# Issuing one of an expert's three weight pairs from ACT's DMA queue instead of SP's

**Profiler page.** One profiled execution on the slowest core, in us unless ns is written; L12 is line 12 of the kernel. 1 busy time (PEld: TensorE's weight loads), 2 busy tenths in 40 slices (PEclk: granted clock), 3 DMA queues, 4 the chain that ended last, 5 costly groups with the idle time before them and its releaser, 6 DMA issues.

```text
span 1083.0 us, 12658 instructions
## 1 busy us (share of the span) xinstructions
PE 1031.8 (95%) x5097; PEld 411.4 (38%) x5097; DVE 223.4 (21%) x637; ACT 154.9 (14%) x388; POOL 20.6 (2%) x49
## 2 busy tenths in 40 slices
PE   7899999999999999999999999999999999998996
PEld 5686654333333333333333333333333333332332
DVE  3344433111111111111111111111112101111112
ACT  2323332011100001111111111111101000111102
POOL 4001000000000000000000000000000000000000
PEclk9999999999999999999999999999999999999999
DMA  9972469999999999999999999999999999999993
GB/s 280 318 306 78 156 222 374 427 418 427 427 429 435 430 429 433 430 429 433 433 431 427 438 432 426 437 432 428 432 434 430 427 436 429 428 433 430 425 424 140
DMA packets 34282, 423.33 MB, mean 391 GB/s; under 512 B 7986, under 2 KB 12130, under 8 KB 18244
## 3 DMA queue, kind: packets, MB, share of 16 engines
q1 hardware_dynamic: 34100, 422.37, 93.2%
q10 hardware_dynamic: 144, 0.39, 0.1%
HBM read 421.70 MB, written 1.05 MB: 390 GB/s over the span
## 4 chain that ended last, share of the span: by engine, by line
PE 81%; DMA 14%; DVE 3%; ACT 1%; issue 1%; DVEq 0%; SPq 0%
PE ps L1103 34%; PE ps L1134 18%; DMA ring<-in_w_up_dram 14%; PE ps L1146 5%; PE ps L1059 4%; PE ps L892 4%; PE ps L970 3%; PE ps L1084 2%; PE ps L899 2%; PE ps L921 1%; DVE work L1582 1%; PE ps L1074 1%; DVE work L1626 1%; PE ps L1114 1%; PE ps L996 1%; PE ps L1008 1%
## 5 line engine op out<-in xcount | busy, mean ns | idle before, releaser
L1103 PE MATMUL ps<-ring,work 128*64 128x512 f32 x2048 | 451.6, 598 | 8.9 <-DMA ring<-in_w_up_dram 8.8
L1103 PEld LDWEIGHTS ps<-ring,work 128*64 128x64 f32 x2048 | 144.4, 138 | 313.3 <-issue 297.2
L1134 PE MATMUL ps<-ring,work 128*64 128x512 f32 x1008 | 223.3, 595 | 21.1 <-DVE work L1626 21.1
L1591 DVE TENSOR_SCALAR work<-ps 128x512 f32<-128x512 f32 x31 | 21.4, 692 | 645.4 <-PE ps L1103 645.4
L1134 PEld LDWEIGHTS ps<-ring,work 128*64 128x64 f32 x1008 | 70.0, 137 | 154.3 <-issue 128.9
L787 ACT ACTIVATE work<-work 128x512 f32<-128x512 f32 x31 | 19.5, 630 | 457.1 <-DVE work L1591 457.1
L1146 PE MATMUL ps<-work 64*128 64x512 f32 x256 | 63.6, 615 | 0.7 <-ACT work L799 0.7
L1059 PE MATMUL ps<-xt,work 128*64 128x512 f32 x256 | 60.6, 593 | 0.2 <-DVE work L1540 0.2
L799 ACT ACTIVATE work<-ps 128x512 f32<-128x512 f32 x32 | 19.1, 597 | 236.6 <-PE ps L1134 236.6
L892 PE MATMUL ps<-ring 128*128 128x256 f32 x192 | 42.5, 380 | 0.0
L1146 PEld LDWEIGHTS ps<-work 64*128 64x128 f32 x256 | 22.0, 186 | 41.8 <-issue 40.2
(11 more groups left out here) (243 smaller groups left out, 520.1 us busy)
## 6 DMA issues: line engine op xcount, KB each, us to landing
ring<-in_w_up_dram SPq DMA_DIRECT2D x46, 4096.0 KB, 35.9
ring<-in_w_down_dram SPq DMA_DIRECT2D x23, 4096.0 KB, 35.1
ring<-in_w_up_dram SPq DMA_DIRECT2D x35, 2048.0 KB, 14.4
ring<-in_w_down_dram SPq DMA_DIRECT2D x16, 2048.0 KB, 12.3
ring<-in_w_in_dram SPq DMA_DIRECT2D x8, 1024.0 KB, 8.5
ring<-in_w_out_dram SPq DMA_DIRECT2D x2, 1024.0 KB, 12.5
ring<-in_w_out_dram SPq DMA_DIRECT2D x1, 2048.0 KB, 8.7
extra<-in_w_down_dram SPq DMA_DIRECT2D x1, 2048.0 KB, 12.5
```

What stands on the lines that cost most here:

```text
L1103: t = pe.matmul(UP[h * 64:h * 64 + 64, a, :], xgT[:, k, :], row[:, a * 64:(a + 1) * 64, h, :], start=False, stop=(k == KD - 1), skip_group ...
L1134: t = pe.matmul(ps[h * 64:(h + 1) * 64, XG, :], aT[:, j, u * 64:u * 64 + 64], w[:, j * D + h * 512:j * D + (h + 1) * 512], start=(u == 0 a ...
L1591: dve.tensor_scalar(t1, up_pairs[:, 0], 7.0, None, ALU.min).then_inc(swi, 1)
```

**Timings so far.**

| what | value |
|---|---|
| time, median of 3 runs (lowest to highest) | 1081.63 us (1081.44 to 1084.05) |
| the profiled execution's own time, and its span | 1085.19 us, 1083.0 us |
| PE busy | 1031.8 us (95%) |
| ACT busy | 154.9 us (14%) |
| SP's queue (q1) | 422.37 MB, 93.2% of 16 engines' span |
| ACT's queue (q10) | 0.39 MB, 0.1% |
| PE's idle time before the up product (L1103), ended by the weights' DMA | 8.8 us, 7 times |
| a 4 MB load of `w_up`, issue to landing, median | 35.9 us |

**Reference program.**

```python
def clamped_swiglu(h):
    g = jnp.minimum(h[..., 0::2], SWIGLU_LIMIT)
    u = jnp.clip(h[..., 1::2], -SWIGLU_LIMIT, SWIGLU_LIMIT)
    return g * jax.nn.sigmoid(SWIGLU_ALPHA * g) * (u + 1.0)

def expert_block(args):
    xb, e = args
    a = clamped_swiglu(xb @ w_up[e] + b_up[e])      # w_up[e]: 1024 x 2048
    return a @ w_down[e] + b_down[e]                # w_down[e]: 1024 x 1024
```

**Modification.** SP no longer issues the second pair (i = 1) of experts 7 to 29. ACT issues it, at the end of its work for expert b-2: behind the copy of that expert's down product, with the same wait on `down_used`. ACT's loop over experts is unrolled by five for it, since the place in the ring repeats every five experts. Places, semaphores of arrival and TensorE's waits stay as they are.

```diff
@@ load_pairs (SP)
                     if i == 0:
                         sp.wait_ge(up_used, b * UP_UNITS + (4 - 2 * UP_UNITS))
                     elif i == 1:
-                        sp.wait_ge(down_used, b * DOWN_UNITS + (2 - 2 * DOWN_UNITS))
+                        continue
                     else:
                         sp.wait_ge(up_used, b * UP_UNITS + (2 - UP_UNITS))
                     load_pair(b, i, pair_place(pair_at(c, i)), pair_in[pair_at(c, i)])
@@ ACT's loop over the experts
-            with act.Fori(1, TAIL) as i:
+            def load_gate(b, c):
+
+                act.wait_ge(down_used, b * DOWN_UNITS + (2 - 2 * DOWN_UNITS))
+                act.dma_start(pair_place(pair_at(c, 1)), up_v[ds(b, 1), 1].rearrange("a p f -> p (a f)"))\
+                   .then_inc(pair_in[pair_at(c, 1)], 16)
+
+            for i in range(1, SINGLES - 2):
                 run(i)
+            with act.Fori(0, (TAIL - SINGLES) // CYCLE) as m:
+                for r in range(CYCLE):
+                    run(m * CYCLE + (SINGLES - 2 + r))
+                    load_gate(m * CYCLE + (SINGLES + r), r)
+            for b in range(TAIL, TAIL + 2):
+                run(b - 2)
+                load_gate(b, (b - SINGLES) % CYCLE)
             act.wait_ge(wT_done, 1)
             act.activation(WT, ps[2 * E:3 * E, XTB, 128:384], ACT.Copy).then_inc(wT_read, 1)
-            with act.Fori(TAIL, E - 1) as i:
-                run(i)
+            for b in range(TAIL + 2, E + 1):
+                run(b - 2)
+                if b < E - 2:
+                    load_gate(b, (b - SINGLES) % CYCLE)
```

**Forecast.** The prediction took the weight stream to bound the expert loop; expert 29's up product ending 5.4 us later moves the end equally: 1081.6 + 5.4 = 1087 us, range 1079 to 1094.

**Outcome.** The edit cost 0.66% of the run time.

| | before | after |
|---|---|---|
| time, median (lowest to highest) | 1082.40 us (1081.44 to 1084.05), 4 runs | 1089.43 us (1088.59 to 1091.01), 4 runs |
| ratio to before, 95% interval | | 1.0066 (1.0053 to 1.0079) |
| the profiled execution's own time and span | 1085.19 us, 1083.0 us | 1089.07 us, 1086.9 us |

The kernel became 7.0 us slower (1089.43 - 1082.40). The two traces differ by only 3.9 us, mostly because the traced execution of the kernel before lies 2.8 us above its median.

The account below looks back on a forecast made before the run.

Parts of the forecast that it names:

- The weight stream sets the pace, and its total stays: Expert loop from about 640 us: 29.3 us of weight loading against 27.5 us of TensorE per expert; no bytes removed.
- Even sharing, so the moved pair lands in about 20 us and the others later: Weight queues: moved pair lands in about 20 us instead of 38; first pair and down pair on SP's queue wait.
- The wait moves from the second pair to the first and grows: Up product: waits summing to 8.8 us ahead of its second 32 matmuls move to the first pair, where they are worse.
- The sum at expert 29: First pair lands at about 998.4 us; adding 14.2, up ends at 1012.6 instead of 1007.2, and the end moves equally.
- The size: Whole kernel: 5.4 us slower, from expert 29's up product ending at 1012.6 us instead of 1007.2.
- Gaining up to 5 us because the second pair comes early: Up-product waits: up to 5 of 8.8 us go, first pair not held up; 1076.5 us; chance of faster 0.22.
- A cost of the second queue or of ACT's issue by itself: Experiments' rival: each pair moved to ACT's queue costs 0.3 us, 7.0 us over 23 pairs; no chance given.

**Why the prediction was right.**

The main cause: two DMA queues share the same engines about evenly, so a pair (a 4 MB load of weights) issued alone on ACT's queue overtakes pairs on SP's queue that TensorE needs sooner. The order of delivery got worse, the amount did not. At expert 29, the last one whose pair was moved, the `w_up` pair that TensorE waits for lets it go at nearly the same time either way: 997.17 us with the change, 996.75 in the kernel that moves the pairs of experts 7 to 16 only, takes the time of before (1082.25 us) and loads expert 29 in the old order. But with the change it is the first pair, with the whole up product of 13.95 us behind it, and not the second, with half a product of 7.09 us. Moving the pair of expert 29 alone cost nearly the whole loss: 1089.5 us, against 1082.4 before and 1089.4 with all 23 pairs moved.

- **The weight stream sets the pace, and its total stays.** Right. Between 270 and 1000 us the DMA engines moved 431 GB/s before and after, at a busy share of 1.00.
- **Even sharing, so the moved pair lands in about 20 us and the others later.** Right in kind. In a stretch of 20 us with a moved pair on its way, ACT's queue moved 4.19 MB and SP's 4.33. The moved pair took 23.4 us where 20 were forecast; the first pair went to 42.4 us. The Trainium skill states the sharing, though not that it is even, in "DMA: Bandwidth & Descriptors", section "Issuing engines are not separate DMA queues": whichever engine issues them, DMAs run on the same 16 engines and interleave, and issuing from several saves only the issuing time. This trace agrees, with the 4.19 and 4.33 MB; here there was little issuing time to save, as an issue took SP 0.33 us. The forecast had ACT issue 0.7 us later than SP did; the trace shows no such delay, as ACT's issue at 967.15 us came 0.01 us after its copy of the product that it waits for had begun.
- **The wait moves from the second pair to the first and grows.** Right: from 8.8 us in 7 waits to 12.3 in 9, now ahead of the whole up product. A second pair that is there early is of no use while the first is missing.
- **The sum at expert 29.** The forecast took the landing of this expert's first pair, added the up product, and let the end move with it. The first pair was forecast to land at 998.4 us and landed at 997.03; up was to end at 1012.6 and ended at 1011.12 (997.17 + 13.95). From there to the end of the span it is 75.8 us in all five traces: 75.83 before, 75.78 after, 75.77 with only expert 29's pair moved, 75.76 with experts 7 to 16 and with the down pair moved. So the end follows this one product, as the sum assumed.
- **The size.** The forecast was 5.4 us, measured were 7.0. The term that was short is where the up product of expert 29 ends without the change. It was read as 1007.2 from a trace that was itself 2.8 us above the median; in it the second half came 1.6 us later than in the kernel with only experts 7 to 16 moved (998.39 against 996.75), which takes the same time as the kernel before, and ran 8.78 us instead of 7.09, at a mean granted clock of 0.81. From the trace of that kernel up ends at 1003.84 (996.75 + 7.09), and to 1011.12 it is 7.3 us. The other terms went the other way: up with the change ended 1.5 us earlier than forecast.
- **What the prediction left out.** The change makes TensorE wait from expert 13 on, four experts earlier than before. With experts 7 to 16 moved alone these early waits were there too (1.44 and 1.53 us), and the time was that of before (1082.25 us, ratio 0.9999, 0.9990 to 1.0008): the stream ran on during them, later weights landed as early as ever, and later waits fell away. This needs later waits that can fall away. With all 23 pairs moved TensorE was still 6.9 us behind at expert 28 (968.04 us against 961.16 before), with no wait for weights from expert 23 to 28 in either trace, and the wait at expert 29 added only 1.51 us. So the pairs moved before expert 29 would probably have cost most of the loss without it: had TensorE started expert 29 without that wait, up would have ended at 1009.6, still 5.8 us after 1003.84. This is an estimate across traces; no run moved these pairs and left expert 29's in place.
- **The rivals.** Gaining up to 5 us because the second pair comes early did not happen. A cost of the second queue or of ACT's issue by itself would be 3 us for ten pairs and 0.3 us for one; measured were none for ten and 7 for one. With the down pair on ACT's queue in place of the second, the loss rose to 1091.97 us (ratio 1.0085, 1.0070 to 1.0101), because expert 29's second pair then came last, at 1008.4 us.

**What to carry to other kernels.**

Here the DMA engines were busy all the time, so a second queue brought no bytes; it only changed their order, and one queue in the order of need did better. A stream as full in another kernel is the place to expect the same; none was run. To judge such a change, follow the last need: write down which load lands last before it, under each order, and how much work stands behind that load. A wait in the middle need not count, if later waits shrink by as much; where the engine runs on without waits, the lag stays. A median of several executions, not the one traced, is the base for a difference of half a per cent.

**What the runs showed that was not expected.**

After some waits for weights the granted clock was lower for a stretch: the 64 matmuls at 530.61 us took 15.65 us instead of 13.95 after a wait of 1.49 us, and the mean clock of 531 to 560 us was 0.94, while the same run after a wait of 1.46 us at 705.48 kept its 13.95. With only expert 29's pair moved, the 32 matmuls after the wait of 5.20 us took 9.37 us instead of 7.09; from 974 to 976 us the granted clock was 0.50, the lower of its two levels (1.2 GHz), and from 978 on 1.00 (2.4 GHz). A wait for weights does not always come first: expert 23's 64 matmuls took 15.65 us in four of the five traces with no such wait ahead of them, and 13.95 with only experts 7 to 16 moved. In the middle of the stream-bound stretch of the changed kernel it cost little, since the next pair was late anyway: behind the slow products at 530.61 and 647.11 us the next ones, at 559.93 and 676.33, had no wait, where most others had 1.3 to 1.6 us. Behind the last wait it goes into the time in full, as the 1.7 us in the up product of expert 29 with only this expert's pair moved (15.65 against 13.95).
